# Splitting the activations after the gate loop and transposing the output after the down projection, in a fused decoder layer

## The chip, the cores and the metric

The kernel runs on one core of one Trainium2 chip. The metric is the device time of one execution in microseconds; three executions of the kernel before took 1220.3 us in the median (1214.52 to 1222.71). About TensorE, VectorE, ScalarE, GpSimd and SyncE the profile speaks as PE, DVE, ACT, POOL and SP; "SPq" is SyncE's queue of DMA issues, and "PEld" TensorE's loading of weights.

## The reference

One layer of a hybrid decoder for 512 prompt tokens and 8 sample tokens, 1024 channels wide: a modulated RMSNorm, one input projection, two attention groups side by side, an output projection with gate and residual, then the feed-forward network (FFN). All that this case touches is the FFN and the output:

```python
def swiglu(h, w_ffn_in, w_ffn_out):
    g, u = jnp.split(h @ w_ffn_in, 2, axis=-1)
    return (jax.nn.silu(g) * u) @ w_ffn_out

def decoder_layer(x, c, pos, attend, lw):
    ...
    x = x + gate_m * merge_groups(o_mla, o_dsa, lw['g_out'], lw['w_out'])
    h = rms_norm(x, lw['g_norm_ffn']) * (1 + scale_f) + shift_f
    x = x + gate_f * swiglu(h, lw['w_ffn_in'], lw['w_ffn_out'])
```

The FFN's inner width is 2816. All is float32. The outputs are x for the prompt (y_prompt, 512 x 1024), x for the samples (y_sample, 8 x 1024), and new cache rows, which are written early in the kernel.

## The kernel before

The kernel is written engine by engine: each engine has a program of its own (sp_program, pe_program, act_program, dve_program, pool_program), and they wait for each other by semaphores that count up. Activations are held transposed, channels on the 128 partitions and the T = 520 tokens along the free dimension: `xT` is 8 channel tiles of 128 x 520.

**Split arithmetic.** A float32 product is made from three products of a rounded type: w and x are each split in a high part (a rounded copy, type fp32r) and a low part (the rest), and high x high, high x low and low x high are added up in PSUM. `passes` (L1184) issues it: for each of the contraction's tiles k, three pairs and two halves of 260 tokens, six matmuls. VectorE makes the parts, a copy with rounding (CAST in the profile) and a subtract (TENSOR_TENSOR): `split` (L2180) for weights, and L2224 and L2226 for the activations of the FFN.

**Gate and up projections.** The inner width is 22 tiles of 128, called f tiles here (KF = 22). For each of them, TensorE makes a gate pass (into psA) and an up pass (into psV), 8 contraction tiles and so 48 matmuls each (`ffn_turn`, L1206, four passes for two f tiles in one turn, 11 turns). ScalarE writes SiLU of the gate result into `actT` (L1610), VectorE multiplies with the up result (L2221). Weights come in four slots of the buffer `wring`, loaded by SyncE as soon as the pass that used a slot is done, and split by VectorE: `gate_turn` (L2212) has one weight split pair before each product. The high parts of the pass's input h (`xhigh`) lie in the buffer `qiz`.

After each product VectorE at once splits that f tile (L2222 to L2226): the high part goes into `ahigh[k]`, a list of 22 places in buffers that are no longer used (r1, wide, tok, msk, kidxT, latT, kT, vT), and the low part replaces `actT` in place (`alow`, the buffer wide). Because the places differ, the gate loop of VectorE is written out in Python, 11 turns, and not a loop of the hardware.

**Down projection.** Eight channel tiles m; for each, two halves of 11 f tiles (66 matmuls each) accumulate into one PSUM slot (psV). The weights of one half, 128 x 1408 floats (704 KB), lie in one of four slots again; the high part of slot 0 is in `wukv`, of slot 1 in `qiz`, of slots 2 and 3 in r1. Of the first channel tile each f tile waits for its own low part (`a_split`, L1188 and L1235); every half waits for the weight split of its slot (`w_split`). The first four loads wait for the passes that use the same part of wring (L592 to L597). VectorE splits the weights two slots ahead (`down_turn`, L2235) and adds the gated result to xT (`add_gated`, L2196), which counts up `x_new`.

**Output.** The result must be transposed back. In the kernel before, `channels_out(m)` (L1220) stands between the two halves of channel tile m + 1: four transposes of 128 x 128 for the prompt and one for the samples, into psA. ScalarE copies them into `yt`, 128 x 4 x 1024 in the buffer hT, which has room for the whole prompt output, and into `yts` (L1615, L1616). SyncE stores each channel tile (L608, L609): 256 KB in pieces of 512 bytes, and 4 KB for the samples. SyncE's program has these stores behind all loads.

Semaphores that name the places: a_full and a_free count the uses of psA, v_full and v_free those of psV; A_G, V_U, V_DN and A_Y are the numbers at which the gate, up, down and output uses begin.

Of the kernel before, what the change touches and what calls it, by code (L numbers as in the profile page):

```python
# [15 lines left out]
F32 = mybir.dt.float32  # L16
F32R = mybir.dt.float32r
I32 = mybir.dt.int32
ALU = mybir.AluOpType
ACT = mybir.ActivationFunctionType  # L20
# [95 lines left out]
def build(nc, a, o):  # L116
    U = units()
    stack = ExitStack()
    with stack as ctx:
# [6 lines left out]
        def rounded(name, shape):  # L126

            return nc.alloc_sbuf_tensor_at(name + "_r", shape, F32R, offset=place[name])
# [112 lines left out]
        A_G, V_U = nA, nV  # L241
        nA += KF; nV += KF
        V_DN = nV; nV += 8
        A_Y = nA; nA += 8
        win_tiles = [(i, t) for i in range(15) for t in range(U[i][1])]


# [12 lines left out]
        def comb_of(x):  # L260
            if x < 8:
                return wring[:, 4098 + x * 128:4226 + x * 128]
            if x < AHEAD:
# [91 lines left out]
        bias_rows = nc.dram_tensor("bias_rows", [8, 384], F32, kind="Internal").ap()  # L355
        MQ = {1: (0, 256), 2: (256, 640), 3: (640, 1152)}
        actT = wide[:, 0:KF, :]
        yt = hT[:].rearrange("p a t -> p (a t)")[:, 0:4096].rearrange("p (t n) -> p t n", t=4)
        yts = ropeflat[0:NB, 0:D]


        SPLIT, NT = 4, 8 + 2 * KF
# [1 line left out]
        hT_r, qiz_r, wide_r = rounded("hT", [128, KD, T]), rounded("qiz", [128, 8, T]), rounded("wide", [128, 24, T])  # L364
        wide_flat_r = wide_r[:].rearrange("p a t -> p (a t)")
        tok_r, wukv_r = rounded("tok", [128, 5 * 608]), rounded("wukv", [128, 2 * H * 128])
        kidxT_r = rounded("kidxT", [128, T])
        latT_r, kT_r, vT_r = rounded("latT", [128, 2, T]), rounded("kT", [128, T]), rounded("vT", [128, T])
        wtab = r1_r[:, 0:4160].rearrange("p (x l g n) -> p x l g n", x=2, l=2, g=4)
        lhi = [wide_flat_r[:, 9216 + x * 512:9728 + x * 512] for x in range(2)]  # L370
# [10 lines left out]
        draw = [wring[:, s * WD:(s + 1) * WD] for s in range(SPLIT)]  # L381
        dlow = [wring_r[:, s * WD:(s + 1) * WD] for s in range(SPLIT)]
        qizflat_r = qiz_r[:].rearrange("p a t -> p (a t)")
        dhigh = [wukv_r[:, 0:WD], qizflat_r[:, WD:2 * WD], r1_r[:, 5200:5200 + WD], r1_r[:, 5200 + WD:5200 + 2 * WD]]
        xhigh, xlow = qiz_r, hT_r
        alow = wide_r
        ahigh = ([r1_r[:, k * T:(k + 1) * T] for k in range(8)] + [wide_r[:, 22 + k, :] for k in range(2)] +
                 [tok_r[:, k * T:(k + 1) * T] for k in range(5)] + [msk_r[:, k * T:(k + 1) * T] for k in range(2)] +
                 [kidxT_r[:]] + [latT_r[:, k, :] for k in range(2)] + [kT_r[:], vT_r[:]])
        pieces = lambda w: w.rearrange("p (k n) -> p k n", n=128)  # L390

        sa = lambda n: psA[:, n % 2]
# [166 lines left out]
        def sp_tail(sp):  # L559
# [29 lines left out]
            def load_down(s, m, half):  # L589
                sp.dma_start(pieces(draw[s]), wd[:, half * (KF // 2):(half + 1) * (KF // 2), bass.ds(m, 128)]).then_inc(down_w[s], 16)  # L590

            for s in range(4):  # L592
                if s == 1:
                    sp.wait_ge(a_full, A_G + KF)
                else:
                    sp.wait_ge(v_full, V_U + (KF - 1 if s == 0 else KF))
                load_down(s, s // 2 * 128, s % 2)  # L597
            with sp.Fori(1, 4) as i:
                for s in range(4):
# [2 lines left out]
                    else:  # L602
                        sp.wait_ge(v_full, i * 2 + (V_DN + s // 2 - 1))
                    load_down(s, i * 256 + s // 2 * 128, s % 2)
            for m in range(8):
                c = slice(m * 128, (m + 1) * 128)
                sp.wait_ge(a_free, A_Y + m + 1)
                sp.dma_start(o["y_p"][0].rearrange("(t p) c -> p t c", p=128)[:, :, c], yt[:, :, c]).then_inc(y_stored[0], 16)  # L608
                sp.dma_start(o["y_s"][:, 0, c], yts[:, c]).then_inc(y_stored[1], 16)  # L609
            for s in range(2):  # L610
                sp.wait_ge(y_stored[s], 16 * 8)

        def win_count(n):

# [567 lines left out]
        def pe_tail(pe):  # L1182
# [34 lines left out]
                ffn_turn(i)  # L1217
            down = lambda k: (ahigh[k], alow[:, k, :])

            def channels_out(m):  # L1220

                pe.wait_ge(x_new, m + 1)
                pe.wait_ge(a_free, A_Y + m - 1)
                for t in range(4):
                    pe.transpose(sa(A_Y + m)[:, 0, t * 128:(t + 1) * 128], xT[:, m, t * 128:(t + 1) * 128], ident)
                pe.transpose(sa(A_Y + m)[0:NB, 1, 0:128], xT[:, m, SEQ:T], ident).then_inc(a_full, 1)  # L1226

            for m in range(8):
                for half in range(2):
                    n = 2 * m + half  # L1230
                    pe.wait_ge(w_split, NT + n + 1)
                    if half == 0:
                        pe.wait_ge(v_free, V_DN + m - 1)
                    passes(pieces(dlow[n % 4]), pieces(dhigh[n % 4]), down, sv(V_DN + m), half * (KF // 2), KF // 2, KF,
                           (a_split, 1, 0) if m == 0 else None).then_inc((down_used, v_full)[half], 1)  # L1235
                    if half == 0 and m >= 1:
                        channels_out(m - 1)
            channels_out(7)


        SQ, s = {}, 0
# [360 lines left out]
        def act_tail(act):  # L1602
            A = nc.scalar.activation
            if PADA:
                act.wait_ge(a_full, A_SS2 + 2)
                A(stat[0:1, 0, 0:1], sa(A_SS2 + 1)[0:1, 0, 0:1], ACT.Identity).then_inc(a_free, 1)
            with act.Fori(0, KF // 2) as i:
                for s in range(2):
                    act.wait_ge(a_full, i * 2 + (A_G + s + 1))
                    A(actT[:, bass.ds(i * 2 + s, 1), :].rearrange("p a (h t) -> p (a h) t", h=2), sa(A_G + s)[:, :, 0:HT],  # L1610
                      ACT.Silu).then_inc(a_free, 1)
            for m in range(8):
                c = slice(m * 128, (m + 1) * 128)
                act.wait_ge(a_full, A_Y + m + 1)
                A(yt[:, :, c], sa(A_Y + m)[:, 0, :].rearrange("p (t n) -> p t n", t=4), ACT.Identity)  # L1615
                A(yts[:, c], sa(A_Y + m)[0:NB, 1, 0:128], ACT.Identity).then_inc(a_free, 1)  # L1616


        def dve_program(v):
# [571 lines left out]
        def split_down(v, i, s):  # L2191

            split(v, draw[s], dlow[s], dhigh[s], down_w[s], i * 16 + 16, i * 4 + (NT + s))

        def dve_tail(v, link):
# [16 lines left out]
            def gate_turn(i, ahead):  # L2212

                for s in range(2):
                    if s == 0 or ahead:
                        for c in range(2):
                            split_tile(v, i + (2 + (s + 1) // 2), (s + 1) % 2 * 2 + c)
                    v.wait_ge(v_full, i * 2 + (V_U + s + 1))
                    v.wait_ge(a_free, i * 2 + (A_G + s + 1))
                    t = actT[:, bass.ds(i * 2 + s, 1), :].rearrange("p a (h t) -> p (a h) t", h=2)  # L2220
                    v.tensor_tensor(t, t, sv(V_U + s)[:, :, 0:HT], ALU.mult).then_inc(v_free, 1)  # L2221
                    k = i * 2 + s  # L2222
                    v.wait_ge(v_free, V_U + k + 1)
                    v.tensor_copy(ahigh[k], actT[:, k, :]).then_inc(a_high, 1)  # L2224
                    v.wait_ge(a_high, k + 1)
                    v.tensor_tensor(alow[:, k, :], actT[:, k, :], ahigh[k].bitcast(F32), ALU.subtract).then_inc(a_split, 1)  # L2226
                    if k == KF - 2:
                        split_down(v, 0, 0)

            v.wait_ge(tokens_stored, 16 * 15)  # L2230
            for i in range(KF // 2):
                gate_turn(i, i + 1 < KF // 2)
            split_down(v, 0, 1)

            def down_turn(i, ahead):  # L2235
                for s in range(4):
                    if s < 2 or ahead:
                        split_down(v, i + (s + 2) // 4, (s + 2) % 4)
                    if s % 2 == 1:
                        add_gated(sv(V_DN + s // 2), i * 2 + s // 2, 40, i * 2 + (V_DN + s // 2 + 1), s // 2)  # L2240
# [150 lines left out]
```

## Time and profile before

| what | value |
|---|---|
| median of three executions | 1220.3 us |
| the profiled execution | 1220.3 us |
| its span in the profile | 1218.5 us |
| TensorE matmul busy | 1158.3 us (95%) |
| VectorE busy | 678.3 us (56%) |
| ScalarE busy | 401.3 us (33%) |
| mean granted TensorE clock | 0.962 |
| gate and up projections | about 827 to 1082 us |
| down projection | about 1082 to 1213 us |

The span is the time from the first to the last instruction or transfer on the core that the profiler recorded. Matmuls are pipelined, so the busy time of one record (about 0.28 us) is longer than the distance from one to the next; the distance is what counts, and it is read from pieces of the chain. The clock is a share of TensorE's full speed of 2.4 GHz; 0.50 is its lower level of 1.2 GHz.

### The profile page before, as it was taken

To read this page: it belongs to the slowest core of one execution; us is meant where nothing else is said; L and a number is where in the kernel's file an instruction comes from. 1 tells how busy PE (TensorE), PEld (TensorE's weight loads), DVE (VectorE), ACT (ScalarE), POOL (GpSimd) and SP (SyncE) were. 2 spreads that over 40 slices of the span, in tenths; PEclk is the share of its full clock that TensorE was granted. 3 is DMA by queue.
4 is the path that set the end of the run, shared out by engine and by line. 5 is a ranking of instruction groups with operands and counts; after the bars stand their busy time and mean duration, and the time that the engine had idled before them with its cause. 6 is when DMAs were issued, how large, how long until landed. Compare 5 with 4: busy or idle time off the path is not lost.

```text
span 1218.5 us, 22126 instructions
## 1 busy us (share of the span) xinstructions
PE 1158.3 (95%) x9016; PEld 1027.3 (84%) x9016; DVE 678.3 (56%) x1510; ACT 401.3 (33%) x791; POOL 92.5 (8%) x138
## 2 busy tenths in 40 slices
PE   5699999999899999999999999898999999999998
PEld 4588897446487899999989777598999999999998
DVE  0634762753889877778887634424554544544440
ACT  3322333442467655555555424411101101100000
POOL 2000002001203600000000101100000000000000
PEclk8899999997999999999999999758999999999999
DMA  9596662011202102221114376411332332243241
GB/s 316 146 280 185 187 184 87 1 35 55 84 1 79 63 17 79 79 79 50 48 62 130 120 261 243 175 50 52 100 90 86 90 99 86 86 119 96 79 130 29
DMA packets 141502, 129.15 MB, mean 106 GB/s; under 512 B 17230, under 2 KB 135451, under 8 KB 139340
## 3 DMA queue, kind: packets, MB, share of 16 engines
q1 hardware_dynamic: 137356, 86.89, 24.2%
q0 software_dynamic: 4064, 41.11, 9.3%
q8 instruction: 58, 0.95, 0.3%
q14 instruction: 24, 0.20, 0.1%
HBM read 124.58 MB, written 3.41 MB: 105 GB/s over the span
## 4 chain that ended last, share of the span: by engine, by line
PE 83%; DVE 7%; ACT 3%; DMA 3%; issue 2%; SPq 1%; POOL 0%; DVEq 0%; ACTq 0%
PE psV L1192 21%; PE psV L960 13%; PE psA L1192 11%; PE psA L697 7%; PE psV L1081 3%; PE psV L897 2%; PE psA L1139 2%; PE psV L921 2%; PE psA L940 2%; PE psV L653 2%; PE psV L759 2%; PE psA L1010 1%; PE psA L908 1%; DMA r<-cache_idx,rows_of 1%; PE psV L662 1%
## 5 line engine op out<-in xcount | busy, mean ns | idle before, releaser
L960 PE MATMUL psV<-r_r,wide_r 128*128 128x260 f32 x1536 | 207.5, 288 | 3.6 <-DVE msk L2022 3.0
L960 PEld LDWEIGHTS psV<-r_r,wide_r 128*128 128x128 f32 x1536 | 190.5, 189 | 6.4 <-issue 3.6
L1469 ACT ACTIVATE wring<-psV 128x512 f32<-128x512 f32 x128 | 76.1, 597 | 92.0 <-PE psV L960 69.4
L1192 PE MATMUL psV<-qiz_r,wring_r 128*128 128x260 f32 x528 | 93.9, 283 | 0.0
L2023 DVE TENSOR_REDUCE msk<-wring 128x8 f32<-128x512 f32 x128 | 86.5, 676 | 0.0
L2221 DVE TENSOR_TENSOR wide<-wide,psV 128x520 f32<-128x520 f32 x22 | 15.3, 695 | 127.2 <-PE psV L1192 127.2
L697 PE MATMUL psA<-wide_r,wring_r 128*128 128x260 f32 x432 | 79.8, 289 | 6.5 <-DVE hT_r L2262 6.4
L1192 PEld LDWEIGHTS psV<-qiz_r,wring_r 128*128 128x128 f32 x528 | 76.2, 188 | 0.0
L1192 PE MATMUL psA<-qiz_r,r_r 128*128 128x260 f32 x352 | 71.5, 284 | 1.6 <-DVE hT_r L2158 1.6
L1192 PE MATMUL psA<-qiz_r,wring_r 128*128 128x260 f32 x352 | 71.4, 285 | 0.0
L1192 PE MATMUL psA<-hT_r,r_r 128*128 128x260 f32 x352 | 71.3, 284 | 0.0
L697 PEld LDWEIGHTS psA<-wide_r,wring_r 128*128 128x128 f32 x432 | 63.8, 192 | 7.8 <-issue 5.4
L2185 DVE TENSOR_TENSOR wring_r<-wring,r_r 128x1024 fp32r<-128x1024 f32 (+1 forms) x47 | 60.8, 1294 | 1.6
L1994 DVE TENSOR_TENSOR wide_r<-psA,wide_r 128x512 fp32r<-128x512 f32 x64 | 43.8, 685 | 24.1 <-ACT wide_r L1451 23.6
L1192 PEld LDWEIGHTS psA<-qiz_r,r_r 128*128 128x128 f32 x352 | 54.9, 191 | 1.7 <-DVE hT_r L2158 1.7
L1192 PEld LDWEIGHTS psA<-qiz_r,wring_r 128*128 128x128 f32 x352 | 54.7, 190 | 0.0
L1192 PEld LDWEIGHTS psA<-hT_r,r_r 128*128 128x128 f32 x352 | 54.6, 190 | 0.0
L1610 ACT ACT_TABLE_LOAD x11 | 14.1, 1283 | 117.9 <-PE psA L1192 117.9
L1610 ACT ACTIVATE wide<-psA 128x520 f32 x22 | 13.3, 605 | 106.3 <-PE psA L1192 106.2
L1615 ACT ACTIVATE hT<-psA 128x512 f32<-128x512 f32 x8 | 4.8, 598 | 132.2 <-PE psA L1226 132.2
L2201 DVE SCALAR_TENSOR_TENSOR xT<-psV,modT,xT 128x260 f32 (+1 forms) x8 | 3.9, 489 | 76.5 <-PE psV L1192 76.5
L1451 ACT ACTIVATE wide_r<-psA 128x512 fp32r<-128x512 f32 x64 | 37.9, 593 | 17.2 <-PE psA L940 17.2
(518 smaller groups left out, 2578.8 us busy)
## 6 DMA issues: line engine op xcount, KB each, us to landing
wring<-w_ffn_in SPq DMA_DIRECT2D x44, 512.0 KB
wide<-w_ada SPq DMA_DIRECT2D x11, 1024.0 KB, 6.7
wring<-w_ffn_out SPq DMA_DIRECT2D x16, 704.0 KB, 4.6
tok<-w_ada SPq DMA_DIRECT2D x9, 1024.0 KB, 7.6
wring<-w_in SPq DMA_DIRECT2D x24, 256.0 KB, 3.3
wring<-w_out SPq DMA_DIRECT2D x8, 512.0 KB
wide<-w_out SPq DMA_DIRECT2D x2, 2048.0 KB, 8.3
wring<-w_in SPq DMA_DIRECT2D x20, 128.0 KB, 2.7
```

Source lines behind the costliest of these rows:

```text
L653: mm = pe.matmul(out[q:q + 32], cT[:, k, :], w[:, k, :], start=(k < 4), stop=(k >= 4), skip_group_check=True)
L697: mm = pe.matmul(sa(n)[:, hf, 0:HT], w[:, kk, :], x[:, kk, hf * HT:(hf + 1) * HT], start=(kk == 0 and w is high and x is hT_hi), stop=(kk ...
L759: mm = pe.matmul(out[0:w, c0:c1], qlatT[:, k, c:c + w], wuq[:, k, c0:c1], start=(k == 0), stop=(k == 2), skip_group_check=True)
L960: mm = pe.matmul(kx[m % 2][:, hf, :], w, wtab[:, b % 2, l, 2 * k + hf, :], start=(k == 0 and w is high and l == 0), stop=(k == 1 and w is ...
L1081: mm = pe.matmul(psV[:, t % 2, 0, :], w, x[:, k, 0:SEQ], start=(k == 0 and w is high and x is xhigh), stop=(k == KD - 1 and w is low), ski ...
L1192: mm = pe.matmul(out[:, hf, 0:HT], w[:, k, :], x[:, hf * HT:(hf + 1) * HT], start=(k0 + k == 0 and x is xh and w is high), stop=(k0 + k == ...
L1451: nc.scalar.activation(lhi[p % 2], lps[p % 2], ACT.Identity).then_inc(lat_high, 1)
L1469: A(sq2[m % 2].rearrange("p (x n) -> p x n", x=2), kx[m % 2][:, :, 0:256], ACT.Square).then_inc(kx_squared, 1)
L1610: A(actT[:, bass.ds(i * 2 + s, 1), :].rearrange("p a (h t) -> p (a h) t", h=2), sa(A_G + s)[:, :, 0:HT], ACT.Silu).then_inc(a_free, 1)
L1994: v.tensor_tensor(llo[p % 2], lps[p % 2], lhi[p % 2].bitcast(F32), ALU.subtract).then_inc(lat_split, 1)
L2023: v.tensor_reduce(sums[b % 2][:, j, :], heads(sq2[m % 2]), AXX, ALU.add).then_inc(page_sums, 1)
L2185: v.tensor_tensor(low, raw, high.bitcast(F32), ALU.subtract).then_inc(w_split, 1)
```

## The change

1. VectorE's gate loop no longer splits the activations. It becomes a hardware loop of 10 turns and one last turn. After it come the weight split of slot 0, and then all 22 activation splits in a row, with the weight split of slot 1 after the eleventh.
2. The high part of down slot 0 moves from wukv into the buffer qiz, which the projection passes read until their end; three f tiles' high parts move into wukv, so that msk and kidxT are no longer used. The load of down slot 1 waits for the last up pass instead of the last gate pass.
3. TensorE's down projection becomes one turn written out and a hardware loop of three, with no transposes in it.
4. After the last gated add come five token tiles (four of the prompt, one of 8 sample tokens), eight transposes each, one ScalarE copy of 1024 columns each, and one store of 512 KB each (32 KB for the samples) in rows of 4096 bytes. `yt` is now a buffer of two slots: the copy of token tile t waits for the store of tile t - 2.

```diff
-        yt = hT[:].rearrange("p a t -> p (a t)")[:, 0:4096].rearrange("p (t n) -> p t n", t=4)
-        yts = ropeflat[0:NB, 0:D]
+        yt = hT[:].rearrange("p a t -> p (a t)")[:, 0:2048].rearrange("p (s n) -> p s n", s=2)
...
-        dhigh = [wukv_r[:, 0:WD], qizflat_r[:, WD:2 * WD], r1_r[:, 5200:5200 + WD], r1_r[:, 5200 + WD:5200 + 2 * WD]]
+        dhigh = [qizflat_r[:, 0:WD], qizflat_r[:, WD:2 * WD], r1_r[:, 5200:5200 + WD], r1_r[:, 5200 + WD:5200 + 2 * WD]]
...
-                 [tok_r[:, k * T:(k + 1) * T] for k in range(5)] + [msk_r[:, k * T:(k + 1) * T] for k in range(2)] +
-                 [kidxT_r[:]] + [latT_r[:, k, :] for k in range(2)] + [kT_r[:], vT_r[:]])
+                 [tok_r[:, k * T:(k + 1) * T] for k in range(5)] + [wukv_r[:, k * T:(k + 1) * T] for k in range(3)] +
+                 [latT_r[:, k, :] for k in range(2)] + [kT_r[:], vT_r[:]])
...
-            for s in range(4):
-                if s == 1:
-                    sp.wait_ge(a_full, A_G + KF)
-                else:
-                    sp.wait_ge(v_full, V_U + (KF - 1 if s == 0 else KF))
+            for s, full in enumerate((KF - 1, KF, KF, KF)):
+                sp.wait_ge(v_full, V_U + full)
                 load_down(s, s // 2 * 128, s % 2)
...
-            for m in range(8):
-                c = slice(m * 128, (m + 1) * 128)
-                sp.wait_ge(a_free, A_Y + m + 1)
-                sp.dma_start(o["y_p"][0].rearrange("(t p) c -> p t c", p=128)[:, :, c], yt[:, :, c]).then_inc(y_stored[0], 16)
-                sp.dma_start(o["y_s"][:, 0, c], yts[:, c]).then_inc(y_stored[1], 16)
+            for t in range(5):
+                w = 128 if t < 4 else NB
+                sp.wait_ge(a_free, A_Y + t + 1)
+                dst = o["y_p"][0, t * 128:(t + 1) * 128, :] if t < 4 else o["y_s"][:, 0, :]
+                sp.dma_start(dst, yt[0:w, t % 2, :]).then_inc(y_stored[t % 2], 16)
...
-            def channels_out(m):
-
-                pe.wait_ge(x_new, m + 1)
-                pe.wait_ge(a_free, A_Y + m - 1)
-                for t in range(4):
-                    pe.transpose(sa(A_Y + m)[:, 0, t * 128:(t + 1) * 128], xT[:, m, t * 128:(t + 1) * 128], ident)
-                pe.transpose(sa(A_Y + m)[0:NB, 1, 0:128], xT[:, m, SEQ:T], ident).then_inc(a_full, 1)
-
-            for m in range(8):
-                for half in range(2):
-                    n = 2 * m + half
-                    pe.wait_ge(w_split, NT + n + 1)
+            def down_turn(i, need=None):
+
+                for s in range(4):
+                    m, half = divmod(s, 2)
+                    pe.wait_ge(w_split, i * 4 + (NT + s + 1))
                     if half == 0:
-                        pe.wait_ge(v_free, V_DN + m - 1)
-                    passes(pieces(dlow[n % 4]), pieces(dhigh[n % 4]), down, sv(V_DN + m), half * (KF // 2), KF // 2, KF,
-                           (a_split, 1, 0) if m == 0 else None).then_inc((down_used, v_full)[half], 1)
-                    if half == 0 and m >= 1:
-                        channels_out(m - 1)
-            channels_out(7)
+                        pe.wait_ge(v_free, i * 2 + (V_DN + m - 1))
+                    passes(pieces(dlow[s]), pieces(dhigh[s]), down, sv(V_DN + m), half * (KF // 2), KF // 2, KF,
+                           need if m == 0 else None).then_inc((down_used, v_full)[half], 1)
+
+            down_turn(0, (a_split, 1, 0))
+            with pe.Fori(1, 4) as i:
+                down_turn(i)
+            pe.wait_ge(x_new, 8)
+            for t in range(5):
+                n, w = A_Y + t, (128 if t < 4 else NB)
+                pe.wait_ge(a_free, n - 1)
+                out = sa(n).rearrange("p b n -> p (b n)")
+                for k in range(KD):
+                    mm = pe.transpose(out[0:w, k * 128:(k + 1) * 128], xT[:, k, t * 128:t * 128 + w], ident)
+                mm.then_inc(a_full, 1)
...
-            for m in range(8):
-                c = slice(m * 128, (m + 1) * 128)
-                act.wait_ge(a_full, A_Y + m + 1)
-                A(yt[:, :, c], sa(A_Y + m)[:, 0, :].rearrange("p (t n) -> p t n", t=4), ACT.Identity)
-                A(yts[:, c], sa(A_Y + m)[0:NB, 1, 0:128], ACT.Identity).then_inc(a_free, 1)
+            for t in range(5):
+                n, w = A_Y + t, (128 if t < 4 else NB)
+                act.wait_ge(a_full, n + 1)
+                if t >= 2:
+                    act.wait_ge(y_stored[t % 2], 16 * (t // 2))
+                A(yt[0:w, t % 2, :], sa(n)[0:w].rearrange("p b n -> p (b n)"), ACT.Identity).then_inc(a_free, 1)
...
-                    k = i * 2 + s
-                    v.wait_ge(v_free, V_U + k + 1)
-                    v.tensor_copy(ahigh[k], actT[:, k, :]).then_inc(a_high, 1)
-                    v.wait_ge(a_high, k + 1)
-                    v.tensor_tensor(alow[:, k, :], actT[:, k, :], ahigh[k].bitcast(F32), ALU.subtract).then_inc(a_split, 1)
-                    if k == KF - 2:
-                        split_down(v, 0, 0)
-
+
+            with v.Fori(0, KF // 2 - 1) as i:
+                gate_turn(i, True)
+            gate_turn(KF // 2 - 1, False)
+            v.wait_ge(v_free, V_U + KF)
             v.wait_ge(tokens_stored, 16 * 15)
-            for i in range(KF // 2):
-                gate_turn(i, i + 1 < KF // 2)
-            split_down(v, 0, 1)
+            split_down(v, 0, 0)
+            for k in range(KF):
+                v.tensor_copy(ahigh[k], actT[:, k, :]).then_inc(a_high, 1)
+                v.wait_ge(a_high, k + 1)
+                v.tensor_tensor(alow[:, k, :], actT[:, k, :], ahigh[k].bitcast(F32), ALU.subtract).then_inc(a_split, 1)
+                if k == KF // 2 - 1:
+                    split_down(v, 0, 1)
```

What stands in a row on VectorE around the end of the gate loop, in the kernel before (L2221 is the product, L2224 and L2226 the split of an f tile, L2183 and L2185 a weight split; 1408 columns are a down slot):

```order
L2221 TENSOR_TENSOR wide<-wide,psV 128x520
L2224 CAST kT_r<-wide 128x520
L2226 TENSOR_TENSOR wide_r<-wide,kT_r 128x520
L2183 CAST wukv_r<-wring 128x1408
L2185 TENSOR_TENSOR wring_r<-wring,wukv_r 128x1408
L2221 TENSOR_TENSOR wide<-wide,psV 128x520
L2224 CAST vT_r<-wide 128x520
L2226 TENSOR_TENSOR wide_r<-wide,vT_r 128x520
L2183 CAST qiz_r<-wring 128x1408
L2185 TENSOR_TENSOR wring_r<-wring,qiz_r 128x1408
```

And the same place in the changed kernel, from the last two products to the second f tile (L2219 is the product now, L2228 and L2230 the split of an f tile, L2181 and L2183 a weight split):

```order
L2219 TENSOR_TENSOR wide<-wide,psV 128x520 x2
L2181 CAST qiz_r<-wring 128x1408
L2183 TENSOR_TENSOR wring_r<-wring,qiz_r 128x1408
L2228 CAST r_r<-wide 128x520
L2230 TENSOR_TENSOR wide_r<-wide,r_r 128x520
```

The splits of the f tiles and the weight split of slot 0 have moved from beside the products to behind the last one. Around the eleventh f tile the changed kernel has:

```order
L2228 CAST tok_r<-wide 128x520
L2230 TENSOR_TENSOR wide_r<-wide,tok_r 128x520
L2181 CAST qiz_r<-wring 128x1408
L2183 TENSOR_TENSOR wring_r<-wring,qiz_r 128x1408
L2228 CAST tok_r<-wide 128x520
L2230 TENSOR_TENSOR wide_r<-wide,tok_r 128x520
```

So the weight split of slot 1 stands in the middle of the f tiles' splits. On TensorE, the kernel before has this between the halves of the second channel tile (L1192 are the down matmuls, L1225 and L1226 the transposes):

```order
L1192 MATMUL psV<-tok_r,r_r 128x260 x2
L1192 MATMUL psV<-wide_r,r_r 128x260 x2
L1192 MATMUL psV<-tok_r,wring_r 128x260 x2
L1225 MATMUL psA<-mats,xT 128x128 x4
L1226 MATMUL psA<-mats,xT 8x128
L1192 MATMUL psV<-tok_r,r_r 128x260 x2
```

and the changed kernel has all transposes at its very end, behind the loop of the down projection:

```order
L1187 MATMUL psV<-vT_r,r_r 128x260 x2
L1187 MATMUL psV<-wide_r,r_r 128x260 x2
L1187 MATMUL psV<-vT_r,wring_r 128x260 x2
L1226 REGISTER_ALU
L1226 COMPARE_AND_BRANCH
L1234 MATMUL psA<-mats,xT 128x128 x32
L1234 MATMUL psA<-mats,xT 8x128 x8
```

The 40 transposes are as many as before; where five stood behind each channel tile, eight now stand for each token tile, after all matmuls.

## Rows read from the trace of the kernel before

**Rows 1.** Busy time by stretch: us, PE, PEld, DVE, ACT, POOL, granted clock, DMA share, GB/s.

```profile
806.00:827.00 21.00, 15.61 (x80) 15.26 (x80) 8.78 (x25) 3.88 (x8) 0.00 (x0) 0.50 0.00 1
827.00:1082.00 255.00, 254.82 (x2110) 254.82 (x2111) 119.79 (x151) 27.42 (x33) 0.00 (x0) 0.99 0.30 88
...
1131.00:1197.00 66.00, 66.00 (x555) 65.91 (x555) 25.09 (x34) 2.97 (x8) 0.00 (x0) 1.00 0.35 102
1197.00:1213.00 16.00, 15.78 (x133) 15.55 (x131) 0.74 (x4) 0.74 (x2) 0.00 (x0) 1.00 0.06 18
```

**Rows 2.** The chain that ended last, 827 to 1123 us: start, us, what.

```profile
827.18 7.30 PE psA L1192 x48
834.48 5.77 PE psV L1192 x48
...
1070.92 5.77 PE psA L1192 x48
1076.69 29.48 PE psV L1192 x246
1106.17 0.44 PE psA L1225 x4
1106.61 0.11 PE psA L1226
1106.72 15.79 PE psV L1192 x132
```

**Rows 3.** VectorE in order of time at the start of the down projection: start, us, instruction.

```profile
1082.49 0.70 DVE L2221 TENSOR_TENSOR wide<-wide,psV 128x520 f32<-128x520 f32 x1 [4.46 <-PE psV L1192]
1083.22 0.43 DVE L2224 CAST vT_r<-wide 128x520 fp32r<-128x520 f32 x1
1083.69 0.70 DVE L2226 TENSOR_TENSOR wide_r<-wide,vT_r 128x520 fp32r<-128x520 f32 x1
1084.30 0.89 DVE L2183 CAST qiz_r<-wring 128x1408 fp32r<-128x1408 f32 x1
...
1087.25 0.90 DVE L2183 CAST r_r<-wring 128x1408 fp32r<-128x1408 f32 x1 [0.40 <-DMA wring<-w_ffn_out]
1088.18 1.63 DVE L2185 TENSOR_TENSOR wring_r<-wring,r_r 128x1408 fp32r<-128x1408 f32 x1
1089.72 0.89 DVE L2183 CAST r_r<-wring 128x1408 fp32r<-128x1408 f32 x1
...
1098.55 0.49 DVE L2201 SCALAR_TENSOR_TENSOR xT<-psV,modT,xT 128x260 f32 x1 [6.28 <-PE psV L1192]
```

**Rows 4.** The end of the chain that ended last.

```profile
1204.87 7.93 PE psV L1192 x66
1212.80 0.03 issue
...
1214.03 0.66 PE psA L1225 x4
```

**Rows 5.** SyncE's queue, the last two stores.

```profile
1215.60 0.37 SPq L608 DMA_DIRECT2D y_p<-hT  x1
1216.01 0.41 SPq L609 DMA_DIRECT2D y_s<-rope  x1
```

**Rows 6.** DMA issues: the 704 KB loads, and the eight 256 KB stores' landings.

```profile
wring<-w_ffn_out SPq DMA_DIRECT2D x16, 704.0 KB, 4.6
...
DMA to landing us min/median/max: 2.3/4.0/5.0
```

**Rows 7.** TensorE's transposes of one token tile at the kernel's start.

```profile
15.59 1.09 PE L630 MATMUL psA<-mats,hT 128*128 128x128 f32 x8 [0.24 <-ACT xT L1264]
```

**Rows 8.** ScalarE's copy of 128x1024 from PSUM at the kernel's start.

```profile
12.85 1.02 ACT L1264 ACTIVATE xT<-psA 128x1024 f32<-128x1024 f32 x1 [0.97 <-PE psA L630]
```

**Rows 9.** TensorE at 52 to 60 us: busy, clock, DMA, GB/s; then one instruction.

```profile
52.00:56.00 4.00, 3.75 (x18) 0.59 0.02 4
56.00:60.00 4.00, 2.96 (x18) 1.00 0.00 0
...
57.44 0.51 PE L697 MATMUL psA<-wide_r,wring_r 128*128 128x260 f32 x2 [0.34 <-DVE hT_r L2262]
```

More of the change, by code:

```diff
@@ L243, in build @@
         V_DN = nV; nV += 8
-        A_Y = nA; nA += 8
+        A_Y = nA; nA += 5
         win_tiles = [(i, t) for i in range(15) for t in range(U[i][1])]
@@ L366, in build @@
         tok_r, wukv_r = rounded("tok", [128, 5 * 608]), rounded("wukv", [128, 2 * H * 128])
-        kidxT_r = rounded("kidxT", [128, T])
         latT_r, kT_r, vT_r = rounded("latT", [128, 2, T]), rounded("kT", [128, T]), rounded("vT", [128, T])
@@ L604, in sp_tail @@
                     load_down(s, i * 256 + s // 2 * 128, s % 2)
-            for m in range(8):
-                c = slice(m * 128, (m + 1) * 128)
-                sp.wait_ge(a_free, A_Y + m + 1)
-                sp.dma_start(o["y_p"][0].rearrange("(t p) c -> p t c", p=128)[:, :, c], yt[:, :, c]).then_inc(y_stored[0], 16)
-                sp.dma_start(o["y_s"][:, 0, c], yts[:, c]).then_inc(y_stored[1], 16)
-            for s in range(2):
-                sp.wait_ge(y_stored[s], 16 * 8)
+            for t in range(5):
[3 more added lines that the diff above has]
+                sp.dma_start(dst, yt[0:w, t % 2, :]).then_inc(y_stored[t % 2], 16)
+            sp.wait_ge(y_stored[0], 48)
+            sp.wait_ge(y_stored[1], 32)
         def win_count(n):
```

## The prediction, before the changed kernel ran

> **What bounds the kernel now.** I read the stretches first [rows 1]. From 827 us to 1197 us TensorE is never idle: 254.82 busy of 255 us in the FFN's first half (the gate and up projections), 66.00 of 66 in the second (the down projection), at granted clock 0.99 to 1.00, with VectorE half busy or less. The reader is to see that in this part only what holds up TensorE costs time. The chain that ended last says the same in pieces [rows 2]: a projection pass of 48 matmuls takes 5.77 us, so one matmul is 5.77/48 = 0.120 us; the last up pass and the first down channel tile run on without a seam, 29.48 us for 246 matmuls (0.120 each). After that every channel tile is 132 matmuls (15.8 us) and one piece of five transposes, 0.44 + 0.11 = 0.55 us. Then I read VectorE in order of time at the seam [rows 3]: the SiLU product of the last f tile at 1082.49, its split into a high and a low part, and the weight splits. Last, the end of the chain [rows 4] and SyncE's queue [rows 5]: from the last matmul's end at 1212.80 to the span's end are 5.70 us.
>
> **Part 1: the split of the activations is taken out of the gate loop.** In the kernel before, each of the 22 f tiles is split right after its product, in time in which VectorE waits for TensorE, and all but the last are done when the down projection starts. Now the gate loop holds none of it. TensorE loses nothing there and gains nothing (it is full, rows 1). Everything moves to behind the last product, and there TensorE waits.
>
> The price of one split: cast starts 1083.22, subtract 1083.69, next instruction 1084.30 [rows 3], so 0.47 + 0.61 = 1.08 us per f tile; the result is there 0.47 + 0.70 = 1.17 us after the cast starts. TensorE needs 6 matmuls per f tile, 6 x 0.120 = 0.72 us. So for the first channel tile VectorE, not TensorE, sets the pace. A weight split (128x1408) takes 1088.18 - 1087.25 = 0.93 us to its subtract, 1.54 us more until the next instruction, 2.47 us in all, and is ready after 0.93 + 1.63 = 2.56 us.
>
> I lay that on the clock of the profile before, where TensorE would start its down projection at 1082.45:
> - The product ends and VectorE may go on at 1083.22. The weight split of slot 0 now stands behind it, since its high part lies in the buffer that the last projection pass reads: f tile 0's cast starts at 1083.22 + 2.47 = 1085.69, and its low part is ready at 1086.86. TensorE stands still for about 4.4 us.
> - 11 f tiles at 1.08, the weight split of slot 1 (2.47), 11 more f tiles: slot 2's weight split begins at 1085.69 + 22 x 1.08 + 2.47 = 1111.92, and is ready at 1114.48. The second channel tile can start at 1114.5. Before, it starts at about 1098.5: VectorE takes the first tile's result at 1098.55 (1076.69 + 5.77 + 15.8 by rows 2 makes 1098.3).
>
> So the seam costs 16.0 us, in three pieces: 4.4 of waiting, 10 of a channel tile that takes 26 instead of 16, and 1.7 for slot 2. Slot 3 is split by 1117, during the second tile's first half; slots 0 and 1 of the next turn are done before the second tile ends at 1130.3. From there the loads and splits are as far ahead as before.
>
> **Part 2: buffers and loads.** The high part of slot 0 moves, three f tiles' high parts move; sizes stay, cost 0. The load of slot 1 waits for the last up pass instead of the last gate pass, 5.8 us later, at 1082.5. A 704 KB load lands in 4.6 us [rows 6], three at once let us say by 1091; slot 1 is wanted by VectorE only at 1097.6. Covered by 6 us; without the cover a late load would move the seam one for one. TensorE's down projection as a loop: the projection loop's passes are equally long in every turn (5.77, rows 2), so a turn costs nothing that can be seen; 0, at most 0.5 us for three turns.
>
> **Part 3: the transposes leave the down projection.** Seven pieces of 0.55 us go from between the matmuls: -3.8 us. Last matmul's end: 1212.80 + 16.0 - 3.8 = 1225.0, that is +12.2 us.
>
> **Part 4: the end.** Before, seven of eight channel tiles were copied and mostly stored when the last matmul ended; what was left took 5.70 us. Now all 2 MB of output is left, in five token tiles through a buffer of two slots. Counted from the last matmul's end:
> - gated add, until the first transpose: 1214.03 - 1212.80 = 1.23 [rows 4]; eight transposes of the first token tile 1.09 [rows 7]: 2.35 with the hand-over.
> - ScalarE's copy of 128x1024: 1.02 [rows 8]: 3.4. The store is issued.
> - Store of 512 KB: no such store stands in the trace. The nearest are the last 256 KB store, issued 1215.60, landed by 1218.5, so at most 2.9 us, and the 704 KB load, 4.6 us; on the line between them 512 KB takes 2.9 + 256/448 x 1.7 = 3.9 us. Bounds: 2.3 and 5.0, the least and the most of the eight 256 KB stores [rows 6]. Landed at 7.3.
> - The third tile's copy waits for that slot, then copy and store again: 7.3 + 1.02 + 0.05 + 3.9 = 12.3. The fourth runs beside it, one copy later, in the other slot.
> - The fifth (8 sample tokens) waits for the third's store: copy 1.02, and its 32 KB store, for which I take the 4 KB store's 2.5 us from issue at 1216.01 to the span's end [rows 5]: 15.9.
>
> Against 5.70 that is +10.2 us, between 10.2 - 2 x 1.6 = 7.0 and 10.2 + 2 x 1.1 = 12.4 by the bounds of the stores. The Trainium skill (DMA: Bandwidth & Descriptors, section "Anatomy of one DMA") puts a transfer at about 2.0 us plus its bytes over 436 GB/s, an estimate of 3.2 us for 512 KB; by that the end would be 1.4 us shorter.
>
> **Sum.** +16.0 - 3.8 + 10.2 = +22.4 us, of which 12.2 by the last matmul. The profiled span of 1218.5 becomes 1240.9; the profiled execution took 1220.3 us, 1.8 more than its span, and is itself the median of the three runs. Forecast 1220.3 + 22.4 = 1242.7 us, 1.8% slower. About 1% is what a measurement of this kernel can tell from no change (its three runs lie from 1214.5 to 1222.7).
>
> **Rivals.**
> - A, the clock falls at the seam. For: where TensorE stood still and had small work between 806 and 827 us, the granted clock was 0.50 [rows 1], and the first projection pass after it took 7.30 us instead of 5.77 [rows 2]; now it would stand still for 4.4 us. Against: at 52 to 60 us TensorE is fed tile by tile by VectorE just as here, with a gap of 0.34 us before every six matmuls, and the clock rose to 1.00 in that very stretch and stayed [rows 9]. If only the start is slow, VectorE stays the pace and it costs 0. If the clock stays at its lower level, half of full speed, through the paced tile, a matmul takes up to 2 x 0.120 us and an f tile 1.44 against VectorE's 1.08: the first half ends at 1086.9 + 11 x 1.44 = 1102.7, the second at 1118.6, so the second channel tile starts 4.1 late and loses 1.5 more (the 7.30 against 5.77) until the clock is up: +5.6, time 1248.3. The Trainium skill (TensorE: Matmul & The Clock Gate, section "HAM oscillation") says that a kernel which waits between bursts of matmuls starts each burst at half the clock again; by that rule this case is the +5.6.
> - B, the stores are slower than that line, as two of 512 KB are in flight at once: 5.0 us each makes the end +12.4, the sum +24.6, and the small last store behind them 1 more: 1246.
> - C, the end is cheaper: both stores land in the least that the eight took, 2.3 us, since nothing else loads the queues then: 22.4 - 3.2 = +19.2: 1239.5. Against: those stores are of half the size.
> - D, not slower: the projections gain from VectorE's leaving. VectorE gives back 22 x 1.08 = 24 us of work in the 255 us of the gate loop, and if matmuls are held up by what VectorE does beside them, they get shorter. It would have to give 22.4/2112 = 0.0106 us per matmul, 0.120 to 0.109, to cancel all; from about 0.005 on, the loss would be within 1%. Time if so 1220 or less. Against: in the last channel tile VectorE is busy 0.74 of 16 us [rows 1] and half a tile's 66 matmuls still take 7.93 us, 0.120 each [rows 4]. The Trainium skill (TensorE: Matmul & The Clock Gate, section "Back-to-back issue gap") gives N/2.4 + 2.5 ns, an estimate of 0.111 us for 260 columns: that much room it leaves, but no row shows it used.
>
> A seam that costs less because TensorE catches up is no rival: slot 2's weight split stands behind all f tiles on VectorE, so the second channel tile can't start before 1114.5 whatever TensorE does.
>
> **How the numbers follow.** Forecast 0.60; A 0.15; B 0.11; C 0.09; D 0.03; the rest 0.02 (something that I didn't see). The range: from C with 4 us for the scatter of the runs, 1235, to A with 2, 1250. Slower by over 1% (over 1232.5) holds in all but D and the rest: 0.94; within 1% 0.05; faster 0.01.
>
> **What would show it.** In the profile after: VectorE busy without a gap from 1083 to about 1117, in the order weight split, 11 f tiles, weight split, 11 f tiles, weight split; TensorE idle 4.4 us before the first down matmul, then gaps of 0.36 us per six matmuls; the first channel tile 26 us long; the later ones 15.8 us with no transposes between; five copies at the end with two waits for stores of about 3 us each, and 15.9 us between the last matmul and the span's end. The forecast is wrong if the last matmul isn't 12 us later (11 to 14), if the projection passes aren't 5.77 us, or if the end is under 13 or over 18 us.

## The result

The changed kernel takes 1240.92 us (median of four runs, 1238.33 to 1242.38) against 1220.42 for the kernel before in the same comparison: ratio 1.0164, 95% interval 1.0137 to 1.0192. It is slower by 20.0 us (16.7 to 23.4). The forecast was 1242.7, with a range of 1235 to 1250. The profiled execution took 1241.13 us, its span is 1239.3.

The two kernels are laid side by side from one instruction that both have: VectorE's last product (1082.49 us in the span before, 1083.07 in the one after). Its start differs by 0.6 us here, and by up to 4.5 us between the profiles of all kernels below (1080.28 to 1084.80). That is scatter from what lies ahead of the second pass and not the changed gate loop: from the second pass to this product it is 248.01 us in both kernels (834.48 to 1082.49 and 835.06 to 1083.07). So all sums are made from this instruction on. The second and the last pass of the changed kernel, for [rows 2]:

```profile
835.06 5.77 PE psV L1187 x48
...
1077.26 5.78 PE psV L1187 x48
```

The stretches of the changed kernel, first columns as in [rows 1]:

```profile
827.00:1082.00 255.00, 254.34 (x2105) 254.35 (x2106) 93.94 (x109) 27.44 (x33) 0.00 (x0) 0.99 0.29 85
1082.00:1087.00 5.00, 1.03 (x9) 0.82 (x7) 3.83 (x5) 0.00 (x0) 0.00 (x0) 0.98 0.53 150
1087.00:1099.00 12.00, 11.24 (x66) 10.84 (x66) 11.64 (x22) 0.00 (x0) 0.00 (x0) 0.72 0.48 118
1099.00:1113.00 14.00, 10.50 (x65) 8.24 (x65) 13.60 (x24) 0.00 (x0) 0.00 (x0) 1.00 0.19 53
...
1147.00:1223.00 76.00, 76.00 (x636) 76.00 (x635) 25.66 (x36) 0.00 (x0) 0.00 (x0) 1.00 0.24 67
```

The gate loop is as full as before, although VectorE has 25.9 us less to do in it (93.94 against 119.79). The first 31 us after it are new: TensorE has holes there, and VectorE has none. From the second channel tile on TensorE is full again (the row from 1147, and the chain below).

VectorE in order of time at the seam, the counterpart of [rows 3]:

```profile
1083.07 0.69 DVE L2219 TENSOR_TENSOR wide<-wide,psV 128x520 f32<-128x520 f32 x1 [10.84 <-PE psV L1187]
1083.80 0.89 DVE L2181 CAST qiz_r<-wring 128x1408 fp32r<-128x1408 f32 x1
1084.72 1.63 DVE L2183 TENSOR_TENSOR wring_r<-wring,qiz_r 128x1408 fp32r<-128x1408 f32 x1
1086.27 0.42 DVE L2228 CAST r_r<-wide 128x520 fp32r<-128x520 f32 x1
1086.72 0.70 DVE L2230 TENSOR_TENSOR wide_r<-wide,r_r 128x520 fp32r<-128x520 f32 x1
1087.34 0.42 DVE L2228 CAST r_r<-wide 128x520 fp32r<-128x520 f32 x1
...
1111.79 0.70 DVE L2230 TENSOR_TENSOR wide_r<-wide,vT_r 128x520 fp32r<-128x520 f32 x1
1112.40 0.89 DVE L2181 CAST r_r<-wring 128x1408 fp32r<-128x1408 f32 x1
1113.33 1.62 DVE L2183 TENSOR_TENSOR wring_r<-wring,r_r 128x1408 fp32r<-128x1408 f32 x1
```

The order is the one of the change: product, weight split of slot 0, f tiles, with slot 1's weight split among them, then slot 2's. An f tile takes 1087.34 - 1086.27 = 1.07 us. And these are TensorE's three holes in that stretch, each with the instruction that ended it:

```profile
1087.57 0.77 PE L1187 MATMUL psV<-r_r,qiz_r 128*128 128x260 f32 x2 [4.54 <-DVE wide_r L2230]
...
1101.87 0.48 PE L1187 MATMUL psV<-tok_r,qiz_r 128*128 128x260 f32 x2 [2.66 <-DVE wide_r L2230]
...
1115.01 0.51 PE L1187 MATMUL psV<-r_r 128*128 128x260 f32 x2 [1.48 <-DVE wring_r L2183]
```

4.54 us for the first f tile, 2.66 for the first of the second half, 1.48 for slot 2's weights. The second channel tile starts at 1115.01, 31.9 us after the last product; before, the piece of 246 matmuls in [rows 2] ends at 1106.17 with half of the second tile, 66 matmuls of 0.120, so that tile started at 1098.2, 15.8 after the product.

The end of the chain, the counterpart of [rows 4]:

```profile
1115.01 111.10 PE psV L1187 x924
...
1227.33 1.11 PE psA L1234 x8
1228.46 1.03 ACT hT L1614
1229.51 2.71 DMA y_p<-hT
...
1232.31 1.03 ACT hT L1614
1233.36 2.67 DMA y_p<-hT
...
1236.11 1.01 ACT hT L1614
```

Seven channel tiles without a seam, then the chain goes copy, store, copy, store, copy. Each store that a copy waits for is 2.7 us. The landings of the four 512 KB stores, and the issue of the last store at 1237.14, which ends the span at 1239.3:

```profile
DMA to landing us min/median/max: 2.7/2.9/3.0
...
1237.14 0.30 SPq L604 DMA_DIRECT2D y_s<-hT  x1
```

### The profile page after: what moved, and what is told of

The parts are those of the page before. It is cut to its first block, busy times and chain, and to the rows that moved or that the text cites. A ratio compares the mean times of both kernels' runs of the same rounds, so it can differ in the third digit from the quotient of the medians.

```text
span 1239.3 us, 22240 instructions
## 1 busy us (share of the span) xinstructions
PE 1168.3 (94%) x9016; PEld 1032.9 (83%) x9016; DVE 676.0 (55%) x1510; ACT 401.0 (32%) x780; POOL 92.6 (7%) x138
## 4 chain that ended last, share of the span: by engine, by line
PE 79%; DVE 10%; DMA 4%; ACT 3%; issue 2%; SPq 1%; POOL 0%; DVEq 0%; ACTq 0%; POOLq 0%
PE psV L1187 19%; PE psV L955 12%; PE psA L1187 10%; PE psA L692 7%; PE psV L1076 3%; PE psV L892 3%; PE psA L1134 2%; PE psV L916 2%; PE psA L935 2%; PE psV L648 2%; PE psV L754 2%; PE psA L1005 1%; PE psA L903 1%; DVE wide_r L2230 1%; DMA r<-cache_idx,rows_of 1%
## 5 line engine op out<-in xcount | busy, mean ns | idle before, releaser
L2219 DVE TENSOR_TENSOR wide<-wide,psV 128x520 f32 (+1 forms) x22 | 15.3, 697 | 137.6 <-PE psV L1187 137.6
L2183 DVE TENSOR_TENSOR wring_r<-wring,r_r 128x1024 fp32r<-128x1024 f32 (+1 forms) x47 | 60.8, 1294 | 1.6
L1614 ACT ACTIVATE hT<-psA 128x1024 f32<-128x1024 f32 (+1 forms) x5 | 5.0, 1021 | 154.1 <-PE psA L1234 150.5
L1425 ACT ACTIVATE r<-r,stat 128x512 f32<-128x512 f32 (+3 forms) x64 | 35.6, 557 | 22.0 <-DVE stat L1962 21.6
```

Source lines behind the costliest of these rows:

```text
L1425: A(sP[:, u % 3, 0:W], sS[:, u % 3, 0:W], ACT.Exp, scale=-1.0, bias=stat[:, u % 3, 0:1], accum_out=lsum[u // 8 % 2][:, h:h + 1]).then_inc( ...
L2183: v.tensor_tensor(low, raw, high.bitcast(F32), ALU.subtract).then_inc(w_split, 1)
```

## The experiments

Each kernel was timed beside the kernel before. The table has the pieces in us, from the profiles: from the last product to the start of the second channel tile, from the last product to the last matmul's end, from there to the span's end; then the sum of the last two, and the measured ratio.

| kernel | to second tile | to last matmul | the end | sum | ratio to before, 95% interval |
|---|---|---|---|---|---|
| before | 15.8 | 130.3 | 5.7 | 136.0 | 1 |
| changed | 31.9 | 143.0 | 13.2 | 156.2 | 1.0164 (1.0137 to 1.0192) |
| e1, end only | | 126.6 | 13.2 | 139.8 | 1.0044 (1.0029 to 1.0058) |
| e2, split only | 31.9 | 146.7 | 5.7 | 152.4 | 1.0121 (1.0106 to 1.0136) |
| e4, filler | 31.9 | 143.0 | 13.2 | 156.2 | 1.0168 (1.0150 to 1.0186) |
| e5, scalar casts | 21.7 | 132.8 | 13.2 | 146.0 | 1.0085 (1.0070 to 1.0101) |
| e3, four slots | 31.9 | 143.0 | 10.8 | 153.9 | 1.0137 (1.0122 to 1.0151) |
| e7, slot 0 early | 29.5 | 140.5 | 13.2 | 153.7 | 1.0157 (1.0142 to 1.0172) |
| e8, three of these | 20.0 | 131.1 | 10.8 | 141.9 | 1.0041 (1.0028 to 1.0054) |

**e1: the new end on the kernel before.** The activation splits stay in the gate loop; TensorE's, ScalarE's and SyncE's parts of the output are those of the change.

```diff
-                    if half == 0 and m >= 1:
-                        channels_out(m - 1)
-            channels_out(7)
+            pe.wait_ge(x_new, 8)
+            for t in range(5):
...
```

> The kernel before with the new end alone (transposes after the down projection, five token tiles, two slots), the activation splits left in the gate loop. Theory 1, the two parts add up: no wait at the start of the down projection, the last matmul 3.8 us earlier than before counted from the last product (126.6 instead of 130.3 us), and 13.2 us from the last matmul to the span's end instead of 5.7: in all +3.7 us against before. Rival, the end is what costs and the split was hidden: most of the 20.8 us are here, +15 or more.

Measured: the last up pass and all 1056 down matmuls are one piece, 132.38 us for 1104:

```profile
1068.71 5.77 PE psA L1191 x48
1074.47 132.38 PE psV L1191 x1104
```

126.6 us to the last matmul and 13.2 after it, as theory 1 has it, +3.8 in the pieces. The measured ratio is +5.4 us (3.5 to 7.1), which holds that. The rival falls: not the end costs the 20 us.

**e2: the split on the kernel before.** Here VectorE's program, the buffers and the load of slot 1 are those of the change, the transposes and the stores are as before.

```diff
-                    v.tensor_copy(ahigh[k], actT[:, k, :]).then_inc(a_high, 1)
...
+            for k in range(KF):
+                v.tensor_copy(ahigh[k], actT[:, k, :]).then_inc(a_high, 1)
...
```

> The kernel before with the activation splits behind the gate loop alone (and the buffers and the load of slot 1 that go with them); transposes and output as before. Theory 1: the second down channel tile starts 31.9 us after the last product instead of 16.0, the seven pieces of transposes of 0.55 us stay, the end takes 5.7 us: +16 us against before. Rival, the end costs most: +5 or less here.

Measured: +16.4 us in the pieces (152.4 against 136.0), +14.8 by the ratio (12.9 to 16.6), with the same three holes in TensorE:

```profile
1085.67 0.77 PE L1189 MATMUL psV<-r_r,qiz_r 128*128 128x260 f32 x2 [4.54 <-DVE wide_r L2229]
1099.97 0.48 PE L1189 MATMUL psV<-tok_r,qiz_r 128*128 128x260 f32 x2 [2.66 <-DVE wide_r L2229]
1113.11 0.51 PE L1189 MATMUL psV<-r_r 128*128 128x260 f32 x2 [1.48 <-DVE wring_r L2182]
```

The two parts add up: 3.8 + 16.4 = 20.2, and the changed kernel has 156.2 - 136.0 = 20.2.

**e4: TensorE kept at work while it waits.** In the changed kernel the clock fell at the first hole, as rival A had it. 36 matmuls whose result nobody reads fill that hole.

```diff
+            pe.wait_ge(a_free, A_G + KF)
+            for x in range(36):
+                pe.matmul(sa(A_Y)[:, x % 2, 0:HT], hT_r[:, 0, 0:128], hT_r[:, 0, 0:HT], start=True, stop=True,
+                          skip_group_check=True)
+
             down_turn(0, (a_split, 1, 0))
```

> The changed kernel with 36 matmuls of 260 columns (4.3 us) into an unused PSUM slot while TensorE waits for the first activation split. Theory 1, VectorE alone sets the pace: the clock stays at 1.00 through the seam, TensorE waits longer per f tile instead, and the second channel tile starts 31.9 us after the last product as without the filler; no change in time (within 0.5 us in the profile). Rival, the clock's fall costs time (28 matmuls at 0.217 instead of 0.120 us are 2.7 us): the second channel tile starts up to 2.7 us earlier.

Measured, TensorE's stretches (busy, granted clock, DMA share, GB/s), first of the changed kernel:

```profile
1081.00:1087.00 6.00, 2.03 (x18) 0.99 0.44 125
1087.00:1094.00 7.00, 6.43 (x31) 0.52 0.83 202
1094.00:1102.00 8.00, 5.16 (x39) 1.00 0.16 42
```

and of the kernel with the filler:

```profile
1081.00:1087.00 6.00, 5.70 (x47) 1.00 0.76 209
1087.00:1094.00 7.00, 6.47 (x40) 1.00 0.54 130
1094.00:1102.00 8.00, 5.05 (x34) 1.00 0.31 92
```

The clock of 0.52 has become 1.00. TensorE's other two holes are as they were, and with the last product at 1081.49 the second tile starts 31.9 us behind it, as without the filler:

```profile
1100.29 0.48 PE L1187 MATMUL psV<-tok_r,qiz_r 128*128 128x260 f32 x2 [2.64 <-DVE wide_r L2235]
...
1113.42 0.51 PE L1187 MATMUL psV<-r_r 128*128 128x260 f32 x2 [1.48 <-DVE wring_r L2188]
```

The ratio is 1.0168 against 1.0164. The low clock costs this kernel nothing. During it TensorE falls behind VectorE, one f tile in 1.30 us against 1.07, and catches up before the middle of the tile, where it has to wait for VectorE in any case.

**e5: the roundings on ScalarE.** ScalarE has nothing to do at the seam. VectorE keeps the 22 subtracts.

```diff
+            act.wait_ge(v_free, V_U + KF)
+            for k in range(KF):
+                A(ahigh[k], actT[:, k, :], ACT.Identity).then_inc(a_high, 1)
...
-                v.tensor_copy(ahigh[k], actT[:, k, :]).then_inc(a_high, 1)
```

> The changed kernel with the 22 roundings of the activations given to ScalarE, VectorE keeps the subtracts. Theory 1: VectorE needs 0.62 instead of 1.08 us per f tile, less than TensorE's 0.72, so TensorE sets the pace of the first channel tile and the seam shrinks from 31.9 us (product to second channel tile) to about 23: 4 of waiting, 15.9 of matmuls, and now also about 3 for the lower clock after the wait, which VectorE's pace no longer covers: -9 us against the changed kernel. Rival, something else than VectorE's pace (weight loads of slots 1 to 3, the waits themselves) holds the first channel tile: less than 3 us gained.

Measured: -10.2 us in the pieces, against the changed kernel; the ratio went from 1.0164 to 1.0085, with intervals apart. The chain at the seam shows VectorE's pace, and the last line is TensorE's start of the second channel tile:

```profile
1085.72 6.71 DVE wide_r L2232 x11
1092.44 0.82 DVE qiz_r L2184
...
1104.14 0.51 PE L1187 MATMUL psV<-r_r 128*128 128x260 f32 x2 [0.21 <-DVE wring_r L2186]
```

11 subtracts in 6.71 us, 0.61 each. The gain is somewhat larger than expected, and theory 1 is right only in part. Inside the tile TensorE sets its own pace, as expected: from 1086.48 on it has no gap. But the 3 us put down for the low clock were too many. The clock was low for 3.4 us this time, and the tile's matmuls take 17.4 us instead of 15.8. TensorE so finishes 0.21 us ahead of slot 2's weight split, and the second tile's date is VectorE's even now.

**e3: no waits for stores.**

```diff
-        yt = hT[:].rearrange("p a t -> p (a t)")[:, 0:2048].rearrange("p (s n) -> p s n", s=2)
+        yt = hT[:].rearrange("p a t -> p (a t)")[:, 0:4096].rearrange("p (s n) -> p s n", s=4)
+        yslot = lambda t, w: yt[0:w, t, :] if t < 4 else ropeflat[0:NB, 0:D]
...
-                if t >= 2:
-                    act.wait_ge(y_stored[t % 2], 16 * (t // 2))
```

> The changed kernel with an output buffer of four slots and a place of its own for the sample tile, so that no copy waits for a store. Theory 1: the two waits for stores are all that stretches the end; the copies follow each other at 1.0 us, the fifth is done 7.5 us after the last matmul and its store lands 2.2 later: 9.7 us instead of 13.2 from the last matmul to the span's end, -3.5 us against the changed kernel. Rival, stores in flight together get slower and take back what the waits cost: less than 1 us gained.

Measured: 10.8 us after the last matmul, -2.4 instead of -3.5. The end of the chain has no store in it any more:

```profile
1232.00 1.05 PE psA L1235 x8
...
1233.08 1.01 ACT rope L1613
```

The fifth copy, ScalarE's last, is done at 1234.09, 7.7 us after the last matmul's end at 1226.36, close to the 7.5 expected. What missed is its store: issued at 1234.12, it ends the span at 1237.2, 3.1 us later, where the changed kernel's needs 2.2. It runs behind stores that are still under way, and those take 3.1 to 3.5 us each instead of 2.7 to 3.0. The landings of its stores:

```profile
DMA to landing us min/median/max: 3.1/3.3/3.5
```

So the rival has a part: the last store, behind the others, takes back 0.9 of the 3.5 us, and 0.2 is that the copies end later than expected. The ratio points the same way, 1.0137 against 1.0164, with intervals that overlap, so 2.4 us is the profile's number.

**e7: slot 0's weight split ahead of the last product.**

```diff
-        dhigh = [qizflat_r[:, 0:WD], qizflat_r[:, WD:2 * WD], r1_r[:, 5200:5200 + WD], r1_r[:, 5200 + WD:5200 + 2 * WD]]
+        dhigh = [wukv_r[:, 0:WD], qizflat_r[:, WD:2 * WD], r1_r[:, 5200:5200 + WD], r1_r[:, 5200 + WD:5200 + 2 * WD]]
...
+                    if s == 1 and not ahead:
+                        split_down(v, 0, 0)
...
-            split_down(v, 0, 0)
```

> The changed kernel with the high part of down slot 0 back in wukv (and the f tiles' places as before), so that slot 0's weight split stands ahead of the last product. Theory 1, VectorE's work in a row is the seam: one weight split of 2.47 us less, so TensorE waits 2.0 instead of 4.5 us for the first f tile and the second channel tile starts 29.4 instead of 31.9 us after the last product: -2.5 us. Rival, the first wait is hidden by the pace of the tile behind it: the first f tile starts earlier, the second channel tile does not.

Measured: 29.5 us to the second tile, -2.5, and a first hole of 2.08 us:

```profile
1083.96 0.48 PE L1188 MATMUL psV<-r_r,wukv_r 128*128 128x260 f32 x2 [2.08 <-DVE wide_r L2232]
```

The other two holes are as large as before. One weight split less in VectorE's row is one weight split less at the second tile; the first wait is not hidden by anything. The ratio's interval overlaps with the changed kernel's, so 2.5 us is the profile's number alone.

**e8: e5, e7 and e3 together.** The edits are those three.

> The changed kernel with the roundings on ScalarE, slot 0's weight split ahead of the last product, and the output buffer of four slots. If the pieces add up: VectorE has 0.6 for the first cast, 22 x 0.62, one weight split of 2.47 and slot 2's 2.6 between the last product and the second channel tile, 20.0 us instead of 31.9; the end is 9.7 instead of 13.2 us: -15.4 us against the changed kernel, still about +4 against the kernel before. Rival, a piece gains only while another is the bound: less than 12 us gained.

Measured: 20.0 us to the second tile, the sum that was expected, and 10.8 for the end (9.7 expected, the last store again). The last product starts at 1084.80, and this piece begins with the second tile:

```profile
1104.80 111.06 PE psV L1189 x924
```

That is 141.9 us, -14.3 against the changed kernel, +5.9 against the one before. By the ratio it is 5.0 us slower than the kernel before (3.4 to 6.6). The pieces add up here too. No version that was run is faster than the kernel before. From the last product to the span's end e8 takes 131.1 + 10.8 us and e1 126.6 + 13.2, the least of all; the kernel before takes 130.3 + 5.7. The new end with four slots and without the moved splits was not run; by these pieces it would be 126.6 + 10.8, an estimate of 1.4 us above the kernel before.

## Why the prediction came out as it did

- **TensorE bounds the FFN and gains nothing from VectorE's leaving the gate loop** (part 1): right. The pass is 5.77 us after as before, and all passes but the first together are 248.01 us in both, with VectorE at 94 instead of 120 us of 255. Rival D, which needed 0.0106 us per matmul, falls. The Trainium skill (TensorE: Matmul & The Clock Gate, section "Back-to-back issue gap") gives N/2.4 + 2.5 ns for an isolated matmul, an estimate of 0.111 us here. The long piece of down matmuls in the changed kernel stays above it, 111.10/924 = 0.120.
- **The seam, +16.0**: 31.94 us from the last product to the second tile, against 32.0 as laid out; against before it is +16.4 in the sum (e2). In the kernel before the second tile started at 1098.2, and the prediction took 1098.5. Its three steps hold by themselves: the weight split at the head (e7, 2.5), the pace of 1.08 per f tile (e5, 22 x 0.46 = 10.1 taken off, 10.2 gained), and slot 2's split behind it all (the hole of 1.48, 1.7 expected).
- **The picture of TensorE inside the first tile was wrong.** The text expected gaps of 0.36 us before every f tile from the start. For the first 8.5 us, eight f tiles, there are none: the clock was at its lower level until about 1093.7 and TensorE slower than VectorE, and then TensorE caught up. The Trainium skill (TensorE: Matmul & The Clock Gate, section "HAM oscillation") says that a kernel which waits between bursts of matmuls starts each burst at half the clock. The trace agrees for the first burst, 0.52 from 1087 to 1094 behind a hole of 4.54 us; the bursts behind the holes of 2.66 and 1.48 us started at 1.00. The prediction tied that rule to its +5.6, but a slow start alone is the mild form of rival A, for which it gave 0, and that came true (e4). The prediction also took the stretch from 52 to 60 us as a sign against a fall of the clock, where the trace shows just what came here. TensorE waited 5.36 us, the clock was 0.50 until 55 us with no gaps between the matmuls, and the gaps of 0.34 us began once it was at 1.00:

```profile
52.23 0.77 PE L697 MATMUL psA<-wide_r,wring_r 128*128 128x260 f32 x2 [5.36 <-DVE hT_r L2262]
```

- **The transposes, -3.8**: -3.7 (e1 against before, and the changed kernel against e2).
- **The end, +10.2**: +7.5. Here the size of one term was off. The 512 KB store was taken at 3.9 us; it takes 2.7, and there are two in the chain: 2.4 us. The sample store takes 2.2 instead of 2.5. The measured end, 13.2 us, lies just inside the 13 to 18 that the prediction allowed. Rival C had the two stores shorter by 3.2 us together, and they are by 2.4; its reason, that nothing else loads the queues, was not tested by itself, but stores that follow each other more closely take longer (e3). The line that gave 3.9 was wrong at both ends. At the lower end stood a bound, 2.9 us, where the last 256 KB store had landed 2.3 us after its issue:

```profile
y_p<-hT SPq DMA_DIRECT2D x1, 256.0 KB, 2.3
```

At the upper end stood a load in rows of 512 bytes, and the 256 KB stores are in pieces of 512 bytes too; the new stores are in rows of 4096 bytes. That last 256 KB store moved 288 GB/s (1216.7 to 1217.3 us), the down loads of the changed kernel in rows of 512 bytes 290 (1088 to 1090), and its stores 397 (1230.8 to 1231.8). This speaks for the rows and not for the direction, but no run changed one of them alone. The Trainium skill (DMA: Bandwidth & Descriptors, section "Anatomy of one DMA") states its 2.0 us plus bytes over 436 GB/s for DMAs that GpSimd issues, and these come from SyncE. Its estimate of 3.2 us was nearer than 3.9, and too long as well; the measurement decides.

- **Loads and the loop on TensorE cost 0**: right. Slot 1 is split at 1098.10, right behind the eleventh f tile, with no wait for its load, and the seven tiles' 924 matmuls are one piece.
- The sum was 22.4 us, the pieces have 20.2, and the comparison 20.0 (16.7 to 23.4).

## What to carry to other kernels

When work of a helping engine is moved from beside the bottleneck's work to a seam where the bottleneck waits for it, count that engine's instructions in a row until the last one for which the bottleneck waits; the start of the second tile, and not the first wait, gives the price. Work that costs nothing in a loop with room in it costs there what the bottleneck's own work does not cover: here 31.9 us of VectorE in a row against 15.8 us of matmuls, 16 us. Half of the change can gain and the whole still lose: the transposes between the matmuls were worth 3.7 us, and doing them all at the end cost 7.5. At the end of a kernel, a buffer of two slots puts a store's latency into the chain for every second tile (two times 2.7 us here, of which four slots took back 2.4).

## What the runs showed of the hardware

- TensorE's clock fell during a wait of 4.54 us (changed kernel, e2, e3) and of 4.08 us (e5), and stayed up where 36 matmuls filled the wait (e4). It came back while the matmuls came one after another at the lower level.
- Behind shorter waits the matmuls began again at 1.00, but in some runs the clock fell afterwards, with TensorE at work. Behind a wait of 2.38 us (e8) it fell about 1.5 us after the matmuls had begun again, and behind the hole of 2.65 or 2.66 us in the tile's middle after about 1.3 us (e7) and 1.8 us (e2), each time for over 3 us. Behind the same hole it stayed up in the changed kernel, e3 and e4. In no case did that move the second channel tile, whose date VectorE sets.
- A 512 KB store in rows of 4096 bytes lands in 2.7 to 3.0 us when at most two are in flight (changed kernel), and in 3.1 to 3.5 when the four are issued about 1 us apart (e3, e8). A 32 KB store takes 2.2 us issued 2.5 us behind the last large one, and 3.1 us issued 1.2 us behind it (e3).
- Rounding 128x520 floats takes 0.42 us on VectorE and, in a row, 0.53 us on ScalarE ((1087.40 - 1083.17)/8, e5). ScalarE in order of time:

```profile
1083.17 4.33 ACT L1611 ACTIVATE r_r<-wide 128x520 fp32r<-128x520 f32 x8 [5.79 <-DVE wide L2222]
1087.40 1.15 ACT L1611 ACTIVATE wide_r<-wide 128x520 fp32r<-128x520 f32 x2
```
